# A whole-array product thrown away in each step of the block inversion of a RWKV-7, short-convolution and expert decoder layer

## The chip, the cores and the metric

One core of a Trainium2 chip. The metric is the device time in microseconds (us) of one execution of the whole program, as a median over runs. TensorE's clock stands in the profile as a share of full speed: 1.00 is 2.4 GHz, 0.50 is 1.2 GHz.

## The reference

One decoder layer on 1024 tokens of width 1024, behind 16 meta tokens (1040 tokens in all), in float32. Two branches run side by side, are merged by gates, and an expert stage follows:

```
y_a = rwkv7_branch(...)                       # 8 heads of 64
y_b = short_conv_branch(cb, cc, ch)
h = h + (sigmoid(gate_a) * y_a + sigmoid(gate_b) * y_b) @ w_o
h = h + moe(rmsnorm(h))                       # top 4 of 32 experts, clamped SwiGLU
```

The heart of the first branch is a recurrence over the tokens, for each head with a 64 x 64 state:

```
sa = S (-kk_t)
S  = S diag(w_t) + sa (kk_t * a_t)^T + v_t k_t^T
y_t = S r_t
```

## The kernel before, in words

The recurrence is computed in chunks of L = 52 tokens, 20 of them. Inside a chunk the token-by-token dependence is a triangular 52 x 52 matrix that must be inverted. A loop over j = 0 to 3 on every engine takes two heads at a time (128 rows). One pass of that loop, on TensorE (PE, `on_tensor`), is: projections of the whole token range with 128 x 128 weights and 260 moving columns (`ring` against `xnT`); transposes of four arrays (L980, `ident`); the chunk matrices, written to banks 4 to 7 and masked by VectorE (DVE) into `AT`; **the inversion**; its application to the right-hand sides (`X`, `Rw`); the pass over the chunks that carries the state `S`, one chunk after another; outputs, group means and variances through the block-of-ones matrix `bones` (128 x 128).

All products go through one helper `mm` at L913, so rows are told apart by their operands.

**The inversion.** The 40 small matrices of a pass (20 chunks, two heads) lie in four blocks (NB = 4) of 10, and the inverse grows over five levels. A step is one level of one block, so there are 20 steps (`STEPS`), and the loop over i runs 21 times, because the second half of a step is issued one turn later:

- group P of step i: 10 products (5 pairs) of `AT` with `Tw` into bank 2 or 3. It waits until DVE has made `Tw` of the level before (transpose, L756) and has read the bank two steps back.
- DVE masks the result into `P1` (L691; the traces and listings shorten it to P, or P_62).
- group D of step i-1: 10 products of `P1` with `Rw` into bank 4 or 5. It waits for `P1`.
- DVE adds it to `Rw` (L691) and, in all but the last level, transposes the block into `Tw` (L756).

Each of the 10 products takes 52 rows and 64 columns of the array and has 52 moving columns; in float32 a product is two MATMUL instructions in the trace, so a group is `x20`. The two products of a pair use the upper and lower rows and the left and right columns of the array. After turns 1, 3 and 4 a group of products `Vt` x `AT` (32, 32 and 16 instructions, into banks 0 and 1) is put in. After turn 20 PE waits for the last `Rw`. In the first steps `Tw` of level 0 depends on GpSimd (POOL, L484 and L487), which prepares the four blocks in turn.

Order between engines is written out by hand: lists of labels (`PE_J`, `DVE_J` and so on), a semaphore that each marked instruction increments, and waits for a label's count. Bank 6 is read by DVE for the chunk matrices before the inversion begins and is next written by the products `Rw` x `X` behind it (bank 6 + g % 2). `rkb` (128 x 1040) is made by DVE before the inversion of its pass and is read on PE near the pass's end.

Of the kernel before, what the change touches and what calls it, by code (L numbers as in the profile page):

```python
# [21 lines left out]
def mixing_program(nc, ctx, a, bank, keep, shared):  # L22
# [20 lines left out]
    CH = TOK // NCH  # L43
# [102 lines left out]
    bones = com("bones", [128, 128])  # L146
# [16 lines left out]
    rkb = com("rkb", [128, TOK])  # L163
# [734 lines left out]
    def on_tensor(pe):  # L898
# [13 lines left out]
        def mm(ps, lhsT, rhs, start=True, stop=True):  # L912
            return nc.tensor.matmul(ps, lhsT, rhs, start=start, stop=stop)  # L913

        def hp(h):
            return slice(HS * h, HS * (h + 1))

        def ep(e):
            return slice(LP * e, LP * e + L)

        def ef(e):
            return slice(LP * e, LP * (e + 1))
# [24 lines left out]
        with pe.Fori(0, NJ) as j:  # L947
# [52 lines left out]
            def state_products(g):  # L1000
                g0, g1 = ((0, 8), (8, 16), (16, 20))[g]
                dve_j.done(pe, ('A', (3, 7, 9)[g]), j, pe_passed)
                if g == 2:
                    act_j.done(pe, ('xa', 0), j, pe_passed)
                for u in range(g0, g1):
                    for e in range(2):
                        ins = mm(bank[g % 2][ef(e), HS * (u - g0):HS * (u - g0 + 1)], ATf[ep(e), u, 2 * L:2 * L + LP],
                                 Vt[ep(e), u // 2, hp(u % 2)])
                pe_j.mark(ins, ('xa', g))

            for i in range(len(STEPS) + 1):
                if i < len(STEPS):
                    l, b = STEPS[i]
                    dve_j.done(pe, ('T', l - 1, b), j, pe_passed)
                    if i >= 2:
                        dve_j.done(pe, ('P',) + STEPS[i - 2], j, pe_passed)
                    for m in range(UB):
                        for e in range(2):
                            ins = mm(bank[2 + i % 2][ef(e), L * m:L * (m + 1)], ATf[ep(e), UB * b + m, 0:LP], Tm[ep(e), UB * b + m, :])
                    pe_j.mark(ins, ('P', l, b))  # L1020
                if 1 <= i <= len(STEPS):
                    l, b = STEPS[i - 1]
                    dve_j.done(pe, ('P', l, b), j, pe_passed)
                    for m in range(UB):
                        for e in range(2):
                            ins = mm(bank[4 + (i - 1) % 2][ef(e), L * m:L * (m + 1)], P1[ep(e), (i - 1) % 2, m, :], Rm[ep(e), UB * b + m, :])
                    pe_j.mark(ins, ('D', l, b))
                if i in XA_AFTER:
                    state_products(XA_AFTER.index(i))
            act_j.done(pe, ('xa', 2), j, pe_passed)  # L1030
            dve_j.done(pe, ('R', LEVELS - 1, NB - 1), j, pe_passed)
            for g in range(2):
# [1317 lines left out]
```

## Time and profile before

| | us |
|---|---|
| median of 3 runs | 2748.65 |
| lowest and highest | 2730.74, 2750.43 |
| the profiled execution, its device time | 2747.56 |
| its span from first to last instruction | 2746.0 |
| mean granted clock of TensorE in it | 0.956 |

The four passes of the loop over j, where the change is, lie in the first 680 us of the span. The profiled execution took 1.56 us more than its span. "Releaser" in a row (`<-`) is what ended an engine's idle time, by the semaphore events; `issue` is time in which the engine waited for nothing that the profile shows, and some matmul records are missing from a trace, so a count can fall short of the program's. A group of matmuls is given as start, length and count; the instructions overlap in the array, so a group's length reaches beyond the start of the next one.

### The profile page before, as it was taken

To read this page: it belongs to the slowest core of one execution; us is meant where nothing else is said; L and a number is where in the kernel's file an instruction comes from. 1 tells how busy PE (TensorE), PEld (TensorE's weight loads), DVE (VectorE), ACT (ScalarE), POOL (GpSimd) and SP (SyncE) were. 2 spreads that over 40 slices of the span, in tenths; PEclk is the share of its full clock that TensorE was granted. 3 is DMA by queue.
4 is the path that set the end of the run, shared out by engine and by line. 5 is a ranking of instruction groups with operands and counts; after the bars stand their busy time and mean duration, and the time that the engine had idled before them with its cause. 6 is when DMAs were issued, how large, how long until landed. Compare 5 with 4: busy or idle time off the path is not lost.

```text
span 2746.0 us, 61801 instructions
## 1 busy us (share of the span) xinstructions
PE 2569.7 (94%) x24341; PEld 2194.8 (80%) x24341; DVE 1736.2 (63%) x2052; ACT 1279.0 (47%) x1379; POOL 514.4 (19%) x593
## 2 busy tenths in 40 slices
PE   7889988898898999998999999999999999999995
PEld 5677867777898999887787788888878888888884
DVE  8656547373422121254667677677679999999996
ACT  3303122131211111143566566666667777777776
POOL 6000000000000000113343342433421121111111
PEclk9988689898999999999999999999999999999997
DMA  5000000000011112155787787887889999999999
GB/s 125 16 3 18 10 11 18 2 25 3 24 46 46 46 46 69 59 131 88 272 294 277 264 295 268 288 295 272 286 317 392 379 377 380 383 384 381 379 380 341
DMA packets 143114, 527.87 MB, mean 192 GB/s; under 512 B 18412, under 2 KB 72272, under 8 KB 91011
## 3 DMA queue, kind: packets, MB, share of 16 engines
q1 hardware_dynamic: 120642, 480.00, 47.3%
q0 software_dynamic: 22336, 45.93, 6.9%
q8 instruction: 103, 1.69, 0.3%
q14 instruction: 33, 0.26, 0.0%
HBM read 492.01 MB, written 33.86 MB: 192 GB/s over the span
## 4 chain that ended last, share of the span: by engine, by line
PE 48%; DMA 3%; issue 1%; DVE 1%; ACT 0%; SPq 0%; POOLq 0%; POOL 0%; ACTq 0%; DVEq 0%
PE bank L2159 13%; PE bank L2160 13%; PE bank L2161 13%; PE bank L2168 5%; DMA raw_first<-in_w_e_up 2%; PE bank L2131 1%; PE bank L2200 1%; PE bank L2147 1%; PE bank L2232 1%; DVE h_fin L2038 0%; PE bank L2137 0%; PE bank L2174 0%; ACT w_hi L1734 0%; DMA x_rows<-hn_d,next_t 0%; DMA h_d<-y_rows,slot_t 0%
## 5 line engine op out<-in xcount | busy, mean ns | idle before, releaser
L1962 DVE TENSOR_TENSOR w_lo<-raw_first,w_hi 128x2048 fp32r<-128x2048 f32 x267 | 601.8, 2286 | 111.5 <-ACT w_hi L1734 111.4
L1734 ACT ACTIVATE w_hi<-raw_first 128x2048 fp32r<-128x2048 f32 x268 | 515.8, 1925 | 235.4 <-DMA raw_first<-in_w_e_up 89.3
L2159 PE MATMUL bank<-w_hi,x_hi 128*128 128x512 f32 x1056 | 421.1, 399 | 4.3 <-ACT yo_rows L1786 4.3
L2161 PE MATMUL bank<-w_hi,x_lo 128*128 128x512 f32 x1056 | 412.5, 391 | 0.0
L2160 PE MATMUL bank<-w_lo,x_hi 128*128 128x512 f32 x1056 | 412.1, 390 | 0.0
L1962 DVE TENSOR_TENSOR w_lo<-raw_rest,w_hi 128x2048 fp32r<-128x2048 f32 x132 | 299.0, 2284 | 2.9 <-ACT w_hi L1734 2.8
L1734 ACT ACTIVATE w_hi<-raw_rest 128x2048 fp32r<-128x2048 f32 x132 | 252.4, 1918 | 91.1 <-PE bank L2200 38.9
L913 PE MATMUL bank<-xm_hi,ring_hi 128*128 128x256 f32 (+1 forms) x896 | 260.9, 291 | 19.8 <-DVE dz L874 8.1
L913 PE MATMUL bank<-xm_hi,ring_lo 128*128 128x256 f32 (+1 forms) x896 | 254.6, 284 | 0.0
L913 PE MATMUL bank<-xm_lo,ring_hi 128*128 128x256 f32 (+1 forms) x896 | 253.5, 283 | 0.0
L2159 PEld LDWEIGHTS bank<-w_hi,x_hi 128*128 128x128 f32 x1056 | 199.2, 189 | 52.2 <-issue 12.8
L2161 PEld LDWEIGHTS bank<-w_hi,x_lo 128*128 128x128 f32 x1056 | 198.6, 188 | 42.6
L2160 PEld LDWEIGHTS bank<-w_lo,x_hi 128*128 128x128 f32 x1056 | 198.9, 188 | 38.9
L2159 PE MATMUL bank<-w_hi,a_hi 128*128 128x512 f32 x528 | 209.5, 397 | 0.0
L2160 PE MATMUL bank<-w_lo,a_hi 128*128 128x512 f32 x528 | 207.0, 392 | 0.0
L2161 PE MATMUL bank<-w_hi,a_lo 128*128 128x512 f32 x528 | 206.0, 390 | 0.0
L913 PE MATMUL bank<-xnT,ring 128*128 128x260 f32 x832 | 193.3, 394 | 3.2 <-ACT pb L523 2.0
L913 PEld LDWEIGHTS bank<-xm_hi,ring_hi 128*128 128x128 f32 x896 | 171.5, 191 | 22.5 <-DVE dz L874 8.3
L913 PEld LDWEIGHTS bank<-xnT,ring 128*128 128x128 f32 x832 | 162.9, 197 | 32.4 <-ACT pb L523 2.4
L882 DVE TENSOR_TENSOR gt<-gt,bank 128x256 f32<-128x256 f32 x64 | 24.1, 418 | 239.6 <-ACT gt L634 239.6
L913 PEld LDWEIGHTS bank<-xm_lo,ring_hi 128*128 128x128 f32 x896 | 171.2, 191 | 0.8
L913 PEld LDWEIGHTS bank<-xm_hi,ring_lo 128*128 128x128 f32 x896 | 170.8, 191 | 0.0
(381 smaller groups left out, 4300.9 us busy)
## 6 DMA issues: line engine op xcount, KB each, us to landing
raw_first<-in_w_e_up SPq DMA_DIRECT2D x134, 1024.0 KB, 7.0
raw_first<-in_w_e_gate SPq DMA_DIRECT2D x68, 1024.0 KB
raw_rest<-in_w_e_gate SPq DMA_DIRECT2D x68, 1024.0 KB
raw_first<-in_w_e_down SPq DMA_DIRECT2D x66, 1024.0 KB, 6.4
raw_rest<-in_w_e_down SPq DMA_DIRECT2D x66, 1024.0 KB
ring<-in_w_in SPq DMA_DIRECT2D x40, 512.0 KB, 4.0
h_all<-in_x SPq DMA_DIRECT2D x8, 512.0 KB, 15.1
hn_d<-hn SPq DMA_DIRECT2D x8, 512.0 KB
```

The costliest lines, as they stand in the source:

```text
L882: nc.vector.tensor_tensor(gt[:, b, m, :], gt[:, b, m, :], bank[4 * b + 2 + m][:, 0:256], ALU.mult).then_inc(gate_mul, 1)
L913: return nc.tensor.matmul(ps, lhsT, rhs, start=start, stop=stop)
L1734: nc.scalar.activation(w_hi[:, j % NRING, :, :], raw_piece(j), ACT.Copy).then_inc(hi_done, 1)
L1962: nc.vector.tensor_tensor(w_lo[:, j % NRING, :, :], raw_piece(j), w_hi[:, j % NRING, :, :].bitcast(f32), ALU.subtract).then_inc(lo_done, 1)
L2131: ins = nc.tensor.transpose(x_bank(f, wide)[:, k * 128:(k + 1) * 128], x_rows[:, c:c + 128], ident[:, :])
L2147: ins = nc.tensor.transpose(ta_ps[:, k * 128:(k + 1) * 128], u_t[:, k * 128:(k + 1) * 128], ident[:, :])
L2159: nc.tensor.matmul(ps[:, :], hi, w_hi[:, slot, k, :], start=start and k == 0, stop=False)
L2160: nc.tensor.matmul(ps[:, :], hi, w_lo[:, slot, k, :], start=False, stop=False)
L2161: ins = nc.tensor.matmul(ps[:, :], lo, w_hi[:, slot, k, :], start=False, stop=stop and k == HK - 1)
L2168: ins = nc.tensor.matmul(ps[OV * c:OV * (c + 1), 0:128], m[:, k0 + k, :], raw_piece(j)[:, k, 128 * c:128 * (c + 1)], start=start and k == ...
L2200: ins = nc.tensor.matmul(ps[:, :], kind_row[:, g % 2, :], bias_t[:, HC * h:HC * (h + 1)], start=False, stop=True)
L2232: nc.tensor.matmul(y_ps[n][:, :], kind_row[:, 2, :], bias_t[:, HC * n:HC * (n + 1)], start=True, stop=False)
```

## The change

One line is added in the loop over the turns of the inversion. In every turn, behind group D and behind the `Vt` x `AT` products where there are any, it multiplies `bones` by the first 260 columns of `rkb` into bank 6, where nobody reads it. It carries no semaphore and no wait.

```diff
                 if i in XA_AFTER:
                     state_products(XA_AFTER.index(i))
+                mm(bank[6][:, 0:CH], bones[:, :], rkb[:, 0:CH])
             act_j.done(pe, ('xa', 2), j, pe_passed)
             dve_j.done(pe, ('R', LEVELS - 1, NB - 1), j, pe_passed)
```

On TensorE, the head of the inversion. In these listings `Tw,AT` is group P, `Rw,P_62` is group D, and REGISTER_ALU belongs to the counting of a wait. Before:

```order
L264 REGISTER_ALU x3
L913 MATMUL bank<-Tw,AT 64x52 x10
L264 REGISTER_ALU
L913 MATMUL bank<-Tw,AT 64x52 x10
L264 REGISTER_ALU
L913 MATMUL bank<-Rw,P_62 64x52 x10
L913 MATMUL bank<-Vt,AT 64x64 x16
L264 REGISTER_ALU
L913 MATMUL bank<-Tw,AT 64x52 x10
```

and now:

```order
L913 MATMUL bank<-Tw,AT 64x52 x10
L913 MATMUL bank<-rkb,bones 128x260
L264 REGISTER_ALU
L913 MATMUL bank<-Tw,AT 64x52 x10
L264 REGISTER_ALU
L913 MATMUL bank<-Rw,P_62 64x52 x10
L913 MATMUL bank<-Vt,AT 64x64 x16
L913 MATMUL bank<-rkb,bones 128x260
L264 REGISTER_ALU
L913 MATMUL bank<-Tw,AT 64x52 x10
```

The first added product stands behind the very first group P, the second behind the first `Vt` x `AT` group; each is ahead of the next group P and of the counting of its wait.

On TensorE, the last turns and what follows the inversion (`Rw,X` is the first product behind it). Before:

```order
L913 MATMUL bank<-Tw,AT 64x52 x10
L264 REGISTER_ALU
L913 MATMUL bank<-Rw,P_62 64x52 x10
L264 REGISTER_ALU
L913 MATMUL bank<-Rw,P_62 64x52 x10
L264 REGISTER_ALU x2
L913 MATMUL bank<-Rw,X 64x52 x40
```

and now:

```order
L913 MATMUL bank<-Tw,AT 64x52 x10
L264 REGISTER_ALU
L913 MATMUL bank<-Rw,P_62 64x52 x10
L913 MATMUL bank<-rkb,bones 128x260
L264 REGISTER_ALU
L913 MATMUL bank<-Rw,P_62 64x52 x10
L913 MATMUL bank<-rkb,bones 128x260
L264 REGISTER_ALU x2
L913 MATMUL bank<-Rw,X 64x52 x40
```

The twenty-first added product stands between the last group D and the wait for the last `Rw`. No instruction of another engine is added, removed or moved.

## Rows read from the trace of the kernel before

**Rows 1.** The page: busy time, and the granted clock in 40 slices of the span.

```profile
PE 2569.7 (94%) x24341; PEld 2194.8 (80%) x24341; DVE 1736.2 (63%) x2052; ACT 1279.0 (47%) x1379; POOL 514.4 (19%) x593
...
PEclk9988689898999999999999999999999999999997
```

**Rows 2.** Windows: the four inversions, first group P to first product behind.

```profile
core 0: us, PE busy (x) PEld busy (x) DVE busy (x) ACT busy (x) POOL busy (x), PEclk, DMA share, GB/s
139.28:172.22 32.94, 27.89 (x881) 26.84 (x881) 25.17 (x61) 1.58 (x3) 3.51 (x5) 1.00 0.01 4
290.00:336.87 46.87, 45.66 (x881) 45.42 (x881) 27.26 (x61) 1.58 (x3) 3.51 (x5) 0.53 0.01 3
451.20:484.16 32.96, 27.61 (x881) 26.65 (x881) 25.11 (x61) 1.58 (x3) 3.51 (x5) 1.00 0.02 4
600.41:632.98 32.57, 27.77 (x881) 26.73 (x881) 25.10 (x61) 1.58 (x3) 3.51 (x5) 1.00 0.01 4
```

**Rows 3.** Timeline of PE, first pass: start us, length us, group, count, idle before.

```profile
139.28 0.79 PE L913 MATMUL bank<-Tw,AT 52*64 52x52 f32 x20 [0.47 <-DVE Tw L756]
140.67 0.79 PE L913 MATMUL bank<-Tw,AT 52*64 52x52 f32 x20 [0.60 <-DVE Tw L756]
141.26 0.78 PE L913 MATMUL bank<-Rw,P 52*64 52x52 f32 x20
...
170.88 0.73 PE L913 MATMUL bank<-Rw,P 52*64 52x52 f32 x18 [0.63 <-issue]
172.22 1.40 PE L913 MATMUL bank<-Rw,X 52*64 52x52 f32 x80 [0.61 <-DVE Rw L691]
```

**Rows 4.** Timeline of DVE, one step of the first pass at the full clock.

```profile
159.98 0.39 DVE L691 TENSOR_TENSOR P<-bank,mlev 128x260 f32<-128x260 f32 x1
160.29 0.41 DVE L691 TENSOR_TENSOR Rw<-bank,Rw 128x260 f32<-128x260 f32 x1
160.74 0.51 DVE L756 STREAM_TRANSPOSE Tw<-Rw 128x320 f32<-128x320 f32 x1
161.18 0.39 DVE L691 TENSOR_TENSOR P<-bank,mlev 128x260 f32<-128x260 f32 x1
```

**Rows 5.** Timeline of PE, second pass.

```profile
307.19 1.33 PE L913 MATMUL bank<-Tw,AT 52*64 52x52 f32 x20
...
309.32 1.33 PE L913 MATMUL bank<-Tw,AT 52*64 52x52 f32 x20
```

**Rows 6.** Windows of 4 us, columns as in rows 2.

```profile
172.00:176.00 4.00, 3.78 (x106) 3.81 (x108) 0.07 (x1) 1.84 (x5) 0.00 (x0) 0.68 0.01 4
316.00:320.00 4.00, 4.00 (x81) 4.00 (x79) 2.74 (x6) 0.00 (x0) 0.00 (x0) 0.50 0.02 4
484.00:488.00 4.00, 3.84 (x101) 3.87 (x103) 0.01 (x1) 1.34 (x5) 0.00 (x0) 0.57 0.02 4
```

**Rows 7.** Timeline of PE, small products followed by whole-array ones, full clock.

```profile
377.92 0.45 PE L913 MATMUL bank<-AT,U 52*64 52x52 f32 x15
378.30 0.70 PE L913 MATMUL bank<-rkb,bones 128*128 128x260 f32 x2
...
380.15 1.92 PE L913 MATMUL bank<-lg,wg2j 128*128 128x260 f32 x8
381.91 1.92 PE L913 MATMUL bank<-y_t,bones 128*128 128x260 f32 x8
```

**Rows 8.** The first two whole-array instructions at the same place, half clock.

```profile
216.66 1.23 PE L913 MATMUL bank<-rkb,bones 128*128 128x260 f32 x2
```

**Rows 9.** Timeline of PE, whole-array transposes followed by small products.

```profile
132.96 0.44 PE L980 MATMUL bank<-ident,v_t 128*128 128x128 f32 x2 [0.25 <-ACT Vt L565]
133.32 0.32 PE L913 MATMUL bank<-ar,bh 64*64 64x104 f32 x4
```

**Rows 10.** Windows: from the end of the first and second inversion to the first `bones` product.

```profile
172.22:216.66 44.44, 36.99 (x865) 31.84 (x865) 10.67 (x32) 4.90 (x11) 0.00 (x0) 0.67 0.01 3
336.87:378.30 41.43, 33.61 (x865) 28.94 (x865) 10.67 (x32) 4.89 (x11) 0.00 (x0) 0.75 0.01 3
```

## The prediction

> **What bounds the kernel now.** I read the page first. PE is busy for 94% of the span, and in the slices that hold the loop over j (the first ten) its granted clock is often under 1.00 [rows 1]. So a change on PE in that loop is on the path unless PE waits there, and the clock is worth as much as the work.
>
> Then the windows of the four inversions [rows 2]. Three of them ran at a clock of 1.00 and took 32.94, 32.96 and 32.57 us. The second had 0.53 and took 46.87 us. The reader is to see two different limits. At the full clock PE is busy for 27.6 to 27.9 us of some 33, so it has about 5 us of holes; at the low clock it is busy for 45.66 of 46.87 us and has none.
>
> The timelines say what the holes are. At the full clock a group of 10 products takes 0.585 us from start to start (140.67 to 141.26) [rows 3], so groups P and D make 1.17 us of a step. DVE needs 1.20 us for one step's mask, sum and transpose (159.98 to 161.18) [rows 4]. DVE is therefore slightly the slower one, and PE waits for it now and then. In the second pass P and D together take 2.13 us (307.19 to 309.32) [rows 5], nearly twice, and there DVE waits. Between the end of an inversion and the next `bones` product 41.4 to 44.4 us pass at a mean clock of 0.75 to 0.67 [rows 10]; the change puts nothing there.
>
> **What the change adds.** 21 products per pass, 84 in all, of 260 columns on the whole array. Nothing is removed, no wait is added, and DVE, ACT, POOL and the DMA queues keep their lists. Bank 6 and `rkb` are not in use by anyone at that time, so there is no one to collide with. The cost is PE's time alone, and it has four parts, in the order in which they happen:
>
> 1. Two MATMUL instructions stream the columns. Eight such instructions take 1.76 us from start to start (380.15 to 381.91) [rows 7], 0.22 us each: 0.44 us.
> 2. From small products to the whole array. Within the small groups the next group starts 0.20 us before the modelled end of the one before (0.79 long, 0.585 apart) [rows 3]. At the change of shape the small group ends at 378.37 and the whole-array product starts at 378.30 [rows 7], an overlap of only 0.07: 0.13 us lost.
> 3. The first whole-array instruction after small ones. One is 0.38 us long (1.92 less seven times 0.22), so the second of the pair that starts at 378.30 and is 0.70 long starts at 378.62, 0.32 after the first instead of 0.22 [rows 7]: 0.10 us.
> 4. Back to small products. Two transposes of 128 columns start at 132.96, and the first small product behind them at 133.32, 0.36 us later [rows 9]. Two streams of 128 columns are 0.22 us by the rate of part 1, so 0.14 is lost, of which some is the first one's start as in part 3. I take 0.10 us.
>
> Sum: 0.77 us per added product at the full clock. No row shows one whole-array product alone between small ones, so this is an estimate put together from both edges. Bounds: 0.44 us, if the weights are always loaded while other products run, and about 1.0 us, if each edge costs half as much again.
>
> **A pass at the full clock.** PE's own work is now: 1.39 us from the first group P to the second (139.28 to 140.67), which ends by a wait for `Tw` [rows 3], and the first added product fits in that hole (0.585 + 0.77 = 1.36); then 38 groups of 0.585 = 22.2 us; the 80 instructions of `Vt` x `AT`, at the same rate per instruction, 2.4 us; 19 added products, 19 x 0.77 = 14.6 us; and from the last group D to the first product behind, 1.34 us (170.88 to 172.22, which has two waits for DVE in it) [rows 3], where the last added product (0.585 + 0.77) just fits. Sum 41.9 us. Without the 14.6 us it would be 27.3 us, and the pass takes 32.8 us on average, so 5.5 us of waits for DVE are swallowed by the new work. PE's step is now 1.17 + 0.77 = 1.94 us against DVE's 1.20, so PE bounds the inversion everywhere and no wait for DVE should be left but the first and the last. Three passes: 3 x 41.9 - 98.5 = +27.2 us.
>
> **The second pass.** It is where the change can give back. In the window 316 to 320 PE was busy for 4.00 of 4.00 us and was granted 0.50 [rows 6], and so it stayed to the end, with small products alone. The other three inversions kept the full clock with the same groups [rows 2], so it takes little to stay there. I take it that with 0.44 us of whole-array streams in each step the clock no longer falls there, and the pass becomes one of 41.9 us: 41.9 - 46.87 = -5.0 us.
>
> By the Trainium skill (TensorE: Matmul & The Clock Gate, section "Part 1: The HAM clock gate") the clock follows how busy the engine has been, and sustained matmul activity releases it. In the window 316 to 320 the engine was busy throughout and got 0.50, so here a busy share alone did not do it; by that rule, extra products would not change a stretch that is already full, which is rival B below.
>
> **Behind the inversions** the clock stood at 0.68 in 172 to 176 and 0.57 in 484 to 488 [rows 6], right after the first and third inversion ended. If denser products before hold it up, about 1 us is won at each: -2 us. How the rest of those 42 us falls is open by some 3 us either way per pass, as the spread of 41.4 to 44.4 shows.
>
> **Sum.** 27.2 - 5.0 - 2 = +20 us on the profiled execution's own 2747.56 us (its span of 2746.0 and 1.56 around it): 2768 us. The median of the runs shown, 2748.65, is 1 us above that execution, so it is +0.7%. What this measurement can tell from no change is about 1%, 27 us. One of the three runs took 2730.74, 17 us less than the profiled one; the slow second inversion is 14 us, so that run may be one in which no inversion fell to half clock. The changed kernel would gain nothing from such a run, and should come out close to 2768 in all.
>
> **Rivals.**
>
> A. *The edges cost nothing.* The whole-array weights are loaded under running products and an added product is 0.44 us. A pass is 27.3 + 19 x 0.44 = 35.6 us, four are 142.5 against 145.3, and the time is 2745 us. For it: most of what is paid in part 2 to 4 is waiting for weights, and PE has loads of its own beside its matmuls. Against it: the three edges in rows 7 and 9 stand in the trace at places where no semaphore holds PE.
>
> B. *The clock does not follow these products.* The second inversion still falls to half clock, and the added products are then pure cost there. At half clock the pair of whole-array instructions is 1.23 us long instead of 0.70 [rows 7, 8], so an added product costs about 0.77 x 1.76 = 1.35 us; the pass is 46.87 + 19 x 1.35 + 0.5 for the last one = 73 us, +26 instead of -5. With +27 of the others it is +53: 2800 us, slower by 2%. It decides as soon as one inversion runs at half clock with the products in it. For it: PE was full in that pass and still got 0.50. Against: the small products use a quarter of the array each, the added ones all of it.
>
> C. *More inversions fall.* If all four ran at half clock: 4 x 73 - 145.3 = +147, 2894 us. Nothing in the rows speaks for it, as three of four stayed at 1.00 with less work.
>
> D. *The change holds more than it costs.* If the edges are cheap and also the 42 us behind each inversion go on at the full clock: their mean clock was about 0.7, and if a quarter of the time went to half clock without need, some 5 us per pass are won: 2745 - 20 = 2725 us, a gain of just under 1%. Against it: that stretch is full of small products and waits of its own, to which nothing is added.
>
> **How the numbers follow.** Forecast (2768): 0.63. A: 0.14. B: 0.14. C: 0.03. D: 0.06. The forecast's own range, from an added product of 0.65 to 0.95 us (76 of them on the path: -9 to +14 us) and some 4 us for the clock behind, is 2755 to 2785. For 8 in 10 it has to take in A below and most of the way to B above: 2744 to 2797. Slower by over 1% (above 2776): B, C and a tenth of the rest, 0.25. Faster by over 1% (below 2721): the far end of D, 0.02. Within 1%: 0.73.
>
> **What the changed profile would show.** Four inversions of 41 to 43 us each at a granted clock of 1.00; a step of about 1.9 us; DVE idle for some 0.7 us per step, put down to PE; 0.7 to 0.8 us from the last small product's slot to the next group's start. It would be wrong if an inversion has a clock near 0.5 (B or C), if a pass is under 38 us (A), or if the stretches behind the inversions change by more than 3 us each.

## The result, and the profile after

| | before | changed |
|---|---|---|
| median of 9 runs, us | 2740.2 | 2762.51 |
| lowest and highest, us | 2723.28, 2760.58 | 2759.07, 2773.03 |
| profiled execution, us | 2747.56 | 2760.0 |
| mean granted clock in it | 0.956 | 0.964 |

The changed kernel is slower by 0.79%: the ratio is 1.0079 with a 95% interval of 1.0051 to 1.0107. The interval does not hold 1, and the change is under the 1% that bounds the forecast's middle class. Its nine times lie within 14 us of each other; those of the kernel before are spread over 37 us.

The windows of the four inversions of the changed kernel, columns as in rows 2:

```profile
137.45:179.44 41.99, 41.99 (x922) 33.61 (x923) 27.13 (x61) 1.58 (x3) 3.51 (x5) 1.00 0.01 3
291.04:333.04 42.00, 42.00 (x923) 33.62 (x923) 27.13 (x61) 1.58 (x3) 3.51 (x5) 1.00 0.01 3
447.96:489.95 41.99, 41.99 (x922) 33.61 (x923) 27.14 (x61) 1.58 (x3) 3.51 (x5) 1.00 0.01 3
605.08:647.08 42.00, 42.00 (x922) 33.62 (x923) 27.14 (x61) 1.58 (x3) 3.52 (x5) 1.00 0.01 3
```

They answer to [rows 2] (the numbers in brackets behind a busy time are counts of instructions; PEld is the loading of weights, which is an instruction of its own). All four are alike to 0.01 us, at a clock of 1.00, and PE has no hole in any. Their sum is 168.0 us against 145.3. The turns, in the timeline of PE, against [rows 3, 5]:

```profile
160.59 0.79 PE L913 MATMUL bank<-Tw,AT 52*64 52x52 f32 x20
161.21 0.75 PE L913 MATMUL bank<-Rw,P 52*64 52x52 f32 x20
161.90 0.70 PE L913 MATMUL bank<-rkb,bones 128*128 128x260 f32 x2
162.53 0.79 PE L913 MATMUL bank<-Tw,AT 52*64 52x52 f32 x20
```

A turn is 162.53 - 160.59 = 1.94 us. Between the end of the `Rw,P` group (161.96) and the added pair (161.90) the overlap is 0.06 us, and the pair takes 0.63 us to the next group. DVE now waits for PE:

```profile
DVE P L691 <- PE bank L913: 9.0, 17, 1.3
DVE Rw L691 <- PE bank L913: 3.6, 18, 0.9
```

(who waited for what, us in total, times, longest; first pass). The stretches behind the inversions, against [rows 10]:

```profile
179.44:217.84 38.40, 31.88 (x866) 25.80 (x865) 10.58 (x32) 4.69 (x11) 0.00 (x0) 0.78 0.01 3
333.04:374.66 41.62, 34.51 (x866) 28.28 (x865) 10.58 (x32) 4.69 (x11) 0.00 (x0) 0.71 0.01 2
489.95:531.90 41.95, 34.48 (x865) 28.27 (x864) 10.58 (x32) 4.69 (x11) 0.00 (x0) 0.72 0.01 3
647.08:688.70 41.62, 34.41 (x865) 28.17 (x865) 10.59 (x32) 4.69 (x11) 0.00 (x0) 0.71 0.01 3
```

Together 163.6 us; before, the four took 44.44, 41.43, 43.27 and 42.08 us, 171.2 in all, so 7.6 us were won there, 6.0 of them behind the first. The clock right behind an inversion is what differs. In the first 16 us behind the first one, changed and before:

```profile
179.44:195.44 16.00, 12.68 (x497) 11.50 (x496) 4.10 (x12) 4.23 (x9) 0.00 (x0) 1.00 0.01 3
```

```profile
172.22:188.22 16.00, 12.88 (x379) 12.38 (x382) 2.67 (x6) 4.23 (x9) 0.00 (x0) 0.75 0.01 3
```

In the changed kernel these 16 us have a clock of 1.00 behind all four inversions, before 0.75, 0.71, 0.90 and 0.86; only later does the clock fall in the changed kernel too. The balance of the two profiled executions, in us: +22.6 in the inversions, -7.6 behind them, -1.8 ahead of the first one (its head is at 137.45 instead of 139.28), and -0.8 in all the rest: +12.4, from 2747.56 to 2760.0. The -1.8 may be chance: in a second profile of the kernel before (e8 below) the head of the first inversion is at 137.88.

### The profile page after: what moved, and what is told of

Read it like the earlier page. It is cut to its first block, busy times and chain, and to the rows that moved or that the text cites. A ratio compares the mean times of both kernels' runs of the same rounds, so it can differ in the third digit from the quotient of the medians.

```text
span 2758.4 us, 62137 instructions
## 1 busy us (share of the span) xinstructions
PE 2603.6 (94%) x24509; PEld 2197.5 (80%) x24509; DVE 1742.1 (63%) x2052; ACT 1278.5 (46%) x1379; POOL 510.6 (19%) x593
## 4 chain that ended last, share of the span: by engine, by line
PE 49%; DMA 2%; issue 1%; DVE 0%; ACT 0%; POOL 0%; POOLq 0%; SPq 0%; ACTq 0%; DVEq 0%
PE bank L2160 13%; PE bank L2161 13%; PE bank L2162 13%; PE bank L2169 5%; PE bank L2132 1%; DMA raw_first<-in_w_e_up 1%; PE bank L2201 1%; PE bank L2148 1%; PE bank L2233 1%; DVE h_fin L2039 0%; PE bank L2175 0%; PE bank L2138 0%; DMA bias_ov<-in_bias_parts 0%; DMA h_d<-y_rows,slot_t 0%; PE bank L2154 0%
```

## The experiments

Each ratio below is to the kernel before on the same chip at the same time, with its 95% interval; it is worked out from all the runs and need not be the quotient of two medians. Sums of inversions and of stretches are taken in the windows of one profiled execution each.

**e1_double.** Two products per turn.

```diff
-                mm(bank[6][:, 0:CH], bones[:, :], rkb[:, 0:CH])
+                for _ in range(2):
+                    mm(bank[6][:, 0:CH], bones[:, :], rkb[:, 0:CH])
```

> Two whole-array products in each turn instead of one. Theory (a product costs 0.44 us of streams, and the two edges between small and whole-array products another 0.33 us per turn, however many products stand between them): the second product adds 0.44 us to each of 19 or 20 turns, a pass is 42.0 + 20 x 0.44 = 50.8 us, all four at a clock of 1.00, and the time is about 35 us above the changed kernel's. Rival (each product costs its 0.77 us wherever it stands): a pass is 42.0 + 20 x 0.77 = 57.4 us, about 61 us above the changed kernel's.

2790.05 us, ratio 1.0153 (1.0115 to 1.0192). Each inversion:

```profile
137.88:188.97 51.09, 51.09 (x964) 41.52 (x965) 27.25 (x61) 1.58 (x3) 3.51 (x5) 1.00 0.01 3
```

This is the first of four that are alike. The second product adds 51.09 - 42.00 = 9.09 us to a pass, 0.45 us for each of 20: streams alone. The other 0.3 us of the first is paid once per turn, at the edges. The rival's 57.4 us is out. The whole time rose by 28 us and not by 36, because the stretches behind the inversions fell again, to 154.9 us in all.

**e2_few.** The product in every fourth turn.

```diff
-                mm(bank[6][:, 0:CH], bones[:, :], rkb[:, 0:CH])
+                if i % 4 == 0:
+                    mm(bank[6][:, 0:CH], bones[:, :], rkb[:, 0:CH])
```

> The product stands in turns 0, 4, 8, 12, 16 and 20 alone. Theory (whole-array products hold the clock and a few are enough, and the pass then is bound by VectorE as before): PE's own work is 27.3 + 4 x 0.77 = 30.4 us, under the 33 us that a pass takes at the full clock, so each pass is 33 to 34 us at 1.00, some 34 us in all under the changed kernel and 0 to 14 us under the kernel before, by how many inversions of that one fell. Rival (the clock needs a product in each turn): at least one pass is at half clock and takes 48 to 54 us.

2740.78 us, ratio 0.9987 (0.9958 to 1.0016); ten runs between 2735.52 and 2751.51, where those of the kernel before went from 2722.33 to 2777.22.

```profile
136.80:170.48 33.68, 32.26 (x893) 29.05 (x893) 25.43 (x61) 1.58 (x3) 3.51 (x5) 1.00 0.01 4
285.91:320.13 34.22, 32.26 (x892) 29.05 (x893) 25.43 (x61) 1.58 (x3) 3.52 (x5) 1.00 0.01 4
436.25:470.40 34.15, 32.13 (x893) 29.05 (x893) 25.34 (x61) 1.58 (x3) 3.53 (x5) 1.00 0.01 4
589.78:623.73 33.95, 32.25 (x892) 29.04 (x893) 25.42 (x61) 1.58 (x3) 3.51 (x5) 1.00 0.01 4
```

As the theory had it, with six products the four inversions of this execution are at 1.00, and they cost 1.2 us of a pass (34.0 against the 32.8 of the three passes at the full clock before). The inversions are 136.0 us, 32 less than with a product in each turn; but behind them the clock is 0.69 to 0.80 and 173.3 us go by, so the denser product buys back 10 us there.

**e3_narrow.** 64 columns in each turn.

```diff
-                mm(bank[6][:, 0:CH], bones[:, :], rkb[:, 0:CH])
+                mm(bank[6][:, 0:64], bones[:, :], rkb[:, 0:64])
```

> The product has 64 columns instead of 260, in each turn. Theory (edges of 0.33 us are independent of the columns): a turn costs 0.11 + 0.33 = 0.44 us more of PE's time, a pass is 27.3 + 19 x 0.44 = 35.7 us at 1.00, 25 us in all under the changed kernel. Rival 1 (the edges scale with the columns or don't exist): a pass is 33 to 34 us, bound by VectorE. Rival 2 (the clock goes by the columns of whole-array work): it falls in a pass, which then takes about 60 us.

2751.66 us, ratio 1.0011 (0.9986 to 1.0037). The passes were 37.06, 38.11, 37.22 and 38.24 us, at 1.00, 1.00, 1.00 and 0.99. In the timeline:

```profile
151.42 0.79 PE L913 MATMUL bank<-Tw,AT 52*64 52x52 f32 x20
152.04 0.75 PE L913 MATMUL bank<-Rw,P 52*64 52x52 f32 x20
152.72 0.43 PE L913 MATMUL bank<-rkb,bones 128*128 128x64 f32 x2
153.08 0.79 PE L913 MATMUL bank<-Tw,AT 52*64 52x52 f32 x20
```

A turn is 1.66 us, so the narrow product costs 1.66 - 1.17 = 0.49 us, against 0.77 for four times the columns. The edges do not scale with the columns. The four passes are 150.6 us, 17 less than the changed kernel's where 25 were expected: the price is 0.05 us higher, and PE has some holes again. The clock held with a quarter of the columns.

**e4_small.** Eight small products of the same time, no whole-array product.

```diff
-                mm(bank[6][:, 0:CH], bones[:, :], rkb[:, 0:CH])
+                for u in range(4):
+                    for e in range(2):
+                        mm(bank[6][ef(e), HS * u:HS * (u + 1)], ATf[ep(e), u, 2 * L:2 * L + LP], Vt[ep(e), u // 2, hp(u % 2)])
```

> The whole-array product is replaced by eight small products of 52 rows and 64 columns of the array (16 instructions, 0.47 us of PE time at full clock) in each turn, also thrown away. Theory (what holds the clock is the whole array; what costs beyond the streams are the edges): no edges, so a pass at the full clock is 27.3 + 19 x 0.47 = 36.2 us, 5.8 us under the changed kernel's; but PE is then full with small products, and as in the second inversion of the kernel before the clock falls to 0.50 in at least one of the four, which takes about 64 us. Rival (any work that fills PE holds the clock): four passes of 36.2 us at 1.00.

2751.47 us, ratio 1.0022 (0.9994 to 1.005), ten runs between 2745.53 and 2755.73. Both halves of the theory missed:

```profile
135.19:176.81 41.62, 38.44 (x1216) 37.06 (x1217) 27.26 (x61) 1.58 (x3) 3.52 (x5) 1.00 0.02 4
443.03:482.38 39.35, 37.31 (x1217) 36.55 (x1217) 27.27 (x61) 1.58 (x3) 3.52 (x5) 1.00 0.02 4
```

(first and third of four, all at 1.00). The clock did not fall, so what held it need not be the whole array. Nor is the gain behind the inversions a matter of the whole array: those stretches were 39.94, 39.48, 38.20 and 39.87 us, 157.5 in all, less than the changed kernel's 163.6. And a pass is 39.4 to 41.6 us, not 36.2: PE has holes of 2.0 to 3.2 us though DVE is idle for 12 us or more of each pass. Some stand in the middle of a group that waits for nothing:

```profile
147.92 0.40 PE L913 MATMUL bank<-Vt,AT 52*64 52x64 f32 x6
149.00 0.50 PE L913 MATMUL bank<-Vt,AT 52*64 52x64 f32 x10 [0.67 <-issue]
```

The kernel before has the same, third pass:

```profile
455.91 0.40 PE L913 MATMUL bank<-Tw,AT 52*64 52x52 f32 x7
457.00 0.56 PE L913 MATMUL bank<-Tw,AT 52*64 52x52 f32 x13 [0.69 <-issue]
...
461.46 0.79 PE L913 MATMUL bank<-Tw,AT 52*64 52x52 f32 x20 [0.74 <-DVE Tw L756]
...
465.61 0.79 PE L913 MATMUL bank<-Tw,AT 52*64 52x52 f32 x20 [0.44 <-issue]
```

The stops in these rows end 4.46 and 4.15 us apart. From 461.46 to 465.61 there are six groups of 20, 120 MATMULs and as many weight loads, and 15 instructions of PE's queue that count and wait: about 255. In the first pass the stops end at 144.54, 149.15, 153.57, 157.67, 161.82, 166.23 and 170.88, and between them the trace has 258, 255, 255, 257, 255 and 256 instructions of PE, loads and waits counted in. The count holds whatever the release is put down to, also at the stops of 149.15 and 461.46 that the profile gives to DVE. The trace's DMA queues show what comes at the same pace. From 141 to 171 us, queue, packets, MB and share:

```profile
q8 instruction: 7, 0.11, 1.6%
```

These are seven packets of 16384 bytes, and they start at 142.31, 146.61, 151.06, 155.38, 159.59, 163.74 and 168.12, one ahead of each of the seven stops' ends, by 2.2 to 2.8 us. So the stops go with the supply of PE's instructions. That PE waits for the packet itself no event in the trace says, and not each boundary has its stop: from 465.61 to 473.76 it is 512 instructions. By the Trainium skill (Runtime: NRT & Kernel Launch, section "Instruction fetch mechanics") an engine's instructions are refilled in blocks of 256, and the cost of a block's boundary is mostly hidden. The count agrees with the first half; the cost does not: holes of 0.4 to 0.7 us per stop stand in these rows.

**e5_dve_less.** From e2_few; DVE's sum over one of a block's five pairs, so that the other pairs of `Rw` are not updated.

```diff
-                    tt(('R', l, b), Rm[:, UB * b:UB * (b + 1), :], bank[4 + (i - 1) % 2][:, 0:UB * L]...
-                       Rm[:, UB * b:UB * (b + 1), :], ALU.add)
+                    tt(('R', l, b), Rm[:, UB * b:UB * b + 1, :], bank[4 + (i - 1) % 2][:, 0:L]...
+                       Rm[:, UB * b:UB * b + 1, :], ALU.add)
```

> The kernel with a product in every fourth turn, and VectorE's sum into Rw made over one matrix of the five of a block (52 columns instead of 260), so that Rw is not fully updated. VectorE's step shrinks by some 0.2 us, to about 1.0 us, below PE's 1.17 us. Theory of the prediction (the holes on PE at the full clock are waits for VectorE): the pass falls from 34.0 us to about 31 us. Theory from the small-product run (they are a stop in the supply of instructions, about once in 256 of PE's instructions): the pass stays within 0.5 us of 34.0, and the holes of 0.3 to 1.1 us stand in the middle of groups, put down to issue.

2738.28 us in one run. The sum took 0.21 us instead of 0.41:

```profile
151.08 0.21 DVE L691 TENSOR_TENSOR Rw<-bank,Rw 128x52 f32<-128x52 f32 x1
151.33 0.51 DVE L756 STREAM_TRANSPOSE Tw<-Rw 128x320 f32<-128x320 f32 x1
```

and DVE's busy time in a pass fell from 25.4 to 21.9 us. The passes did not follow:

```profile
137.99:171.85 33.86, 32.09 (x892) 29.10 (x892) 21.92 (x61) 1.58 (x3) 3.53 (x5) 1.00 0.01 4
290.44:324.75 34.31, 32.07 (x893) 29.01 (x893) 21.85 (x61) 1.58 (x3) 3.50 (x5) 1.00 0.02 4
```

The four are 135.5 us against 136.0. So DVE does not bound the inversion at the full clock, and the holes are not waits for its step.

**e6_holes and e7_chain.** From e2_few; in e6 one product of 512 columns ahead of the wait for the last `X` (bank 2) and one behind each half of `m` and of `nn` (bank 6); in e7 also one of 260 columns behind every third chunk of the pass that carries `S`.

```diff
+            mm(bank[2][:, 0:512], bones[:, :], rkb[:, 0:512])
             act_j.done(pe, ('xb', 4), j, pe_passed)
...
                 pe_j.mark(ins, ('m', g))
+                mm(bank[6][:, 0:512], bones[:, :], rkb[:, 0:512])
...
                 pe_j.mark(ins, ('nn', g))
+                mm(bank[6][:, 0:512], bones[:, :], rkb[:, 0:512])
...
                 pe_j.mark(ins, ('s', c))
+                if c % 3 == 0:
+                    mm(bank[5][:, 0:CH], bones[:, :], rkb[:, 0:CH])
```

> The kernel with a product in every fourth turn, and behind each inversion five more products of 512 columns: one before group m, one behind each of its two halves, one behind each half of nn. Theory (the clock falls behind the inversions because the products there are small, and what PE does there is partly stopped for instructions, so that a whole-array product fits in the stop): the clock is higher from there to the start of the pass over the chunks; each product costs 0.86 + 0.33 us less the stop that it covers, so the stretch of 42 to 45 us stays at 41 to 45 us and the time is 2735 to 2745 us. Rival (the low clock is what costs there): the stretch falls to 37 to 39 us and the time to about 2720 us.

> As e6_holes, and in the pass over the chunks one product of 260 columns behind every third one. At the full clock a chunk takes 0.80 us and at half clock 0.95. Theory: the clock is at 1.00 in most of that pass, which saves up to 18 x 0.15 = 2.7 us, and six products cost about 6 x 0.5 = 3 us, and the products behind the pass gain 1 to 2 us: the stretch is within 2 us of that of e6_holes. Rival (products at a few places do not hold the clock there): the stretch is 3 to 6 us longer than that of e6_holes.

e6: 2732.78 us, ratio 0.9942 (0.9914 to 0.9971). e7: 2727.07 us, ratio 0.9906 (0.9875 to 0.9937), twelve runs between 2722.85 and 2733.69, the narrowest spread of the four kernels with twelve. It beats both kernels: the changed one took 2762.51. Behind the inversions e6 is at a clock of 0.76 to 0.83 and takes 169.7 us, 42.4 each, as its theory said (the time is 2 us below the 2735 to 2745 expected); but one of its inversions, the second, ran at 0.91 and took 37.37 us, so six products are no guarantee. e7's stretches:

```profile
172.25:211.55 39.30, 34.26 (x888) 25.06 (x887) 10.58 (x32) 4.69 (x11) 0.00 (x0) 1.00 0.01 3
318.94:363.01 44.07, 36.38 (x887) 27.02 (x886) 10.68 (x32) 4.90 (x11) 0.00 (x0) 0.95 0.01 3
471.84:511.69 39.85, 34.25 (x888) 25.05 (x887) 10.58 (x32) 4.69 (x11) 0.00 (x0) 1.00 0.01 3
618.44:658.02 39.58, 34.25 (x887) 25.06 (x886) 10.58 (x32) 4.69 (x11) 0.00 (x0) 1.00 0.01 3
```

162.8 us, three of them at a clock of 1.00 and the second at 0.95. That is 6.9 us under e6, 1.7 per stretch, within the 2 us expected of each.

**e8_before_again.** The kernel before, once more.

> The kernel before, unchanged, in another profiled execution. Theory (the spread of its times, 2722 to 2777 us, comes from how many inversions fall to half clock, 14 us for each whole one, and the changed kernel's times are closer together because none falls): another number of inversions, or other parts of them, has a clock under 1.00 than the one of the first profile, and the time differs from 2747.6 by about 14 us for each. Rival: again the second inversion alone.

2749.3 us. Now the fourth inversion fell, and the second did not:

```profile
287.57:320.37 32.80, 27.78 (x881) 26.75 (x881) 25.21 (x61) 1.58 (x3) 3.52 (x5) 1.00 0.02 4
...
585.41:633.34 47.93, 46.72 (x880) 46.48 (x881) 27.26 (x61) 1.58 (x3) 3.51 (x5) 0.52 0.01 3
```

So which inversion falls is not a matter of its place in the program. One fell again, so the time is nearly that of the first profile. The four stretches behind the inversions took 175.1 us here against 171.2 in the first profile, so some 4 us of that sum are chance. In 23 executions of this program at the time, the mean granted clock went from 0.958 (2738.54 us) to 0.934 (2777.68 us), where the changed kernel's nine lie between 0.961 and 0.967, so the wider spread of the times goes with the clock; that this is the number of inversions that fall no profile here shows.

**e9_chain_only, e10_few_chain3, e11_few_chain2.** Parts of e7 and one variation: products behind every third chunk alone; with every fourth turn of the inversion but without the five of 512 columns; as e10 with every second chunk. Their lines are those of e2 and e7 (`c % 2` in e11).

> The kernel before with nothing in the inversion, and in the pass over the chunks one whole-array product of 260 columns behind every third one (bank 5). If the gain of e7_chain comes from the clock in that pass, the stretch behind each inversion is about 40 us and the time is 10 us under the kernel before's, but still spread over some 14 us per inversion that falls. If the products behind the inversion were needed for it, the stretch stays at 42 to 44 us.

> e7_chain without the five products of 512 columns: every fourth turn, and behind every third chunk. If those five were only filler in stops of the instruction supply, the time is within 4 us of e7_chain's 2727; if they were needed to carry the clock into the pass over the chunks, it is 5 to 12 us longer; if they cost more than they bring, it is 5 us shorter.

> e10 with a product behind every second chunk (9 instead of 6 per pass). In e7_chain a chunk with a product took 1.13 us instead of 0.80, so 3 more per pass cost 1.0 us, 4 us in all. If six are enough for the full clock, the time is 4 us above e10's; if not, it is equal or below.

| | us | ratio to before | four stretches behind, us |
|---|---|---|---|
| e9_chain_only | 2745.35 | 0.999 (0.995 to 1.003) | 189.4 |
| e10_few_chain3 | 2754.91 | 1.003 (0.9997 to 1.0063) | 182.2 |
| e11_few_chain2 | 2764.39 | 1.004 (1.0007 to 1.0074) | 205.2 |

The same six products that took part in e7's gain make the stretch longer without the five: e10's

```profile
326.15:367.44 41.29, 31.15 (x878) 25.47 (x877) 10.68 (x32) 4.69 (x11) 0.00 (x0) 0.96 0.01 3
475.35:524.93 49.58, 40.90 (x877) 31.78 (x876) 10.67 (x32) 4.82 (x11) 0.00 (x0) 0.72 0.01 2
```

have a clock of 0.96 in one pass and 0.72 in the next, and the difference is 8 us. e10 is 28 us above e7 in the median (by the two ratios some 34 us), beyond the 5 to 12 us that I had expected at most. e11's median is another 9 us up, its stretches at a clock of 0.70 to 0.73; but its twelve times go from 2738.2 to 2775.19, its profile is of the second longest of them, and the intervals of the two ratios overlap. e9 has the longer stretches too, of 45.8 to 48.6 us: 18.2 us more than before for 24 products, 0.76 us each, so there they won nothing back. e9's inversions, which are those of the kernel before, took 32.55, 32.59, 33.65 and 37.03 us, the last at 0.81: one fell here too, but only for a part. Why the products behind every third chunk gain with the five others in place (e7) and not without them (e9, e10) is open.

**e12_first.** A product in turn 0 alone (`if i == 0`).

> One product per inversion, in turn 0 alone, where PE waits 0.60 us for Tw anyway. If the fall of the clock is settled at the head of an inversion (in the first profile it came at 293 us, 3 us behind the head of the second), none of four inversions falls and their sum is 131 to 134 us; if the clock is at risk all along, one of the four falls in part or whole, and the times spread as the kernel before's do, 2723 to 2760 us.

2745.29 us, ratio 0.9997 (0.9965 to 1.003). Three passes were 34.23, 33.69 and 33.42 us at 1.00; the fourth was

```profile
589.95:630.86 40.91, 38.26 (x882) 37.14 (x883) 26.49 (x61) 1.58 (x3) 3.52 (x5) 0.71 0.01 3
```

so the clock is at risk all along and not only at the head.

**The inversions of all profiles.** Four profiles have no added product in the inversion behind turn 0 (before, e8, e9, e12), and in each of them one inversion of four fell, to 0.53, 0.52, 0.81 and 0.71. Ten have added work in later turns (changed, e1 to e7, e10, e11): of their forty inversions one fell, e6's second, to 0.91, and the others were at 0.99 or 1.00. So the added work does keep the clock up in the inversion, of whatever shape it is, though not without fail.

## Why the prediction was right, and where a step was not

*The price of a product.* Forecast 0.77 us at the full clock, 0.44 of streams and 0.33 at the edges. A turn measured 1.94 us, as forecast, and e1 put the streams at 0.45. e3 says that the edges do not go by the columns; its price, 0.49 us for 64 columns, is 0.05 above what the parts give. Rival A (edges free, 35.6 us a pass) is out by the passes of 42.0.

*The pass.* Forecast 41.9 us, measured 42.0 four times. Without a whole-array product the forecast's own work of 27.3 us was right as well, but **the step that failed is what the other 5.5 us were**. I called them waits for DVE, since DVE's step is 1.20 us and PE's 1.17. With a shorter DVE step (e5) the pass stayed, and with more small products (e4) PE had holes while DVE was idle. They are stops about every 256 instructions of PE: from start to start the first pass of the kernel before loses 0.3 to 1.0 us at each of seven, 5.4 us in all. The rows ahead of the prediction spoke against DVE already: 20 steps of 1.20 us are 24 us [rows 4], less than PE's own 27.3; DVE was busy for only 25 of 33 us [rows 2]; and the hole ahead of 170.88, counted among the waits for DVE, is put down to `issue` [rows 3]. That the sum was right all the same is in part luck. Such a stop vanishes where PE has enough work per instruction: counting MATMULs and weight loads, 256 of them last 5.8 us in the changed kernel (1845 in 42.0 us) and 4.0 us in PE's own work before (1762 in 27.3 us), and the stops come every 4.1 to 4.6 us. Had the added work been small products, my sum would have been too low, as it was by 4 us for e4.

*The second pass.* Forecast -5.0 us by an unbroken full clock; measured 46.87 to 42.00, -4.9. Rivals B and C are out, and the ten profiles against four say that it was not chance. By the Trainium skill (TensorE: Matmul & The Clock Gate, section "Part 1: The HAM clock gate") sustained activity releases the clock. The kernel before does not agree: PE was busy for 45.66 of 46.87 us in this pass and its mean clock was 0.53 [rows 2]. My own reason was only half shown. I had it that whole-array streams hold the clock; e4 held it in all four inversions without any. What e2, e4 and the changed kernel share is more work of PE; e2's is 0.77 us in one turn of four. What the clock needs is not settled.

*Behind the inversions.* Forecast -2 us, measured -7.6: the mechanism was the one named, as the clock of 1.00 in the 16 us behind each inversion shows, and the size was too small. The size is one pair of profiles, and two of the kernel before differ by 4 us in this sum. e1 with still more work in each turn had 154.9 us there, e4 with small products 157.5, e2 with few 173.3. This term and the 1.8 us ahead of the first inversion are most of what lies between the forecast's +20 and the +12.4 of the profiled executions. Rival D had the gain of 5 us per pass behind the inversions, and with products placed there (e7) part of it exists, 2.1 us per pass against the kernel before.

*The level.* I expected 2768 us and took 2748.65 as the kernel before. More runs put that at 2740.2 and the changed one at 2762.5, so +22 us or 0.8% between the medians, against +0.7% forecast. That these agree more closely than the +12.4 us of the two profiles with the +20 forecast is luck, as the median of the kernel before moved by 8 us with more runs.

## What to carry to other kernels

A throw-away product that holds the clock costs its streams plus one entry and one exit of the array's full width, 0.3 us here, so put several columns in few places rather than a few in each step, and where PE stands still anyway. Weigh it against the runs in which the clock falls, not against one profile: here one inversion in four lost 14 us, and insurance of 9 us on each of the four was too dear, while six products a pass at 1.2 us broke even and the set of e7 gained 0.9%. Test each part with the others in place, since the same products in the pass over the chunks gained 6.9 us with the five others in place (e7 against e6) and made the stretches 9 us longer without them (e10 against e2).

## What the runs showed of the hardware that I had not expected

- PE fed with products of 52 columns runs through its instructions so fast at the full clock that it loses 0.3 to 1.0 us about every 256 of them (matmuls, weight loads and waits together), at the pace at which 16384-byte packets arrive on the instruction queue (seven in 30 us). At half clock, with 53 ns per MATMUL instead of 29, PE was busy for 45.66 of 46.87 us [rows 2], without such stops, and seven packets came in 46 us. This limits what a higher clock can give to small products: 32.6 us for an inversion whose own work is 27.3.
- After an inversion with a product in each turn the clock stayed at 1.00 for 16 us more, behind all four; in the kernel before it was 0.71 to 0.90 over the same time.
- The clock fell in another inversion in another execution of the same program (second, then fourth), and lasted from there to the inversion's end.
- The changed kernel's four inversions agree within 0.01 us; a pass in which PE never stops has no spread.
